# Two-layer decoder trunk: GpSimd's subtractions in the routing stage gated tile by tile on VectorE's searches, other steps moved between chunks

**Profile.** One profiled execution on the slowest core, in us unless ns is written; L12 is line 12 of the kernel. 1 busy time (PEld: TensorE's weight loads), 2 busy tenths in 40 slices (PEclk: granted clock), 3 DMA queues, 4 the chain that ended last, 5 costly groups with the idle time before them and its releaser, 6 DMA issues. The chain is left out here.

```text
span 3742.6 us, 53812 instructions
## 1 busy us (share of the span) xinstructions
PE 3677.8 (98%) x20266; PEld 3263.2 (87%) x20266; DVE 2776.2 (74%) x4663; ACT 1489.8 (40%) x2178; POOL 1022.2 (27%) x654
## 2 busy tenths in 40 slices
PE   9999999999999999999999999999999999999999
PEld 7878888999999999888888787889999999998887
DVE  5256635499988888898762665365999798888997
ACT  2254522344663333333322545233447643333332
POOL 1000000264005555554100000002640065555541
PEclk9999999999999999999999999999999999999999
DMA  4312524354789999999732225243537899999996
GB/s 159 117 63 70 172 84 141 113 185 159 217 259 372 365 360 337 361 414 388 299 130 95 75 67 172 76 146 115 204 144 232 274 368 364 359 344 358 406 389 240
DMA packets 323829, 860.20 MB, mean 230 GB/s; under 512 B 21056, under 2 KB 119360, under 8 KB 298432
## 3 DMA queue, kind: packets, MB, share of 16 engines
q1 hardware_dynamic: 249920, 589.39, 44.2%
q0 software_dynamic: 73728, 268.47, 18.8%
HBM read 763.41 MB, written 94.37 MB: 229 GB/s over the span
## 5 line engine op out<-in xcount | busy, mean ns | idle before, releaser
L97 PE MATMUL bank<-xT_low,u_high 128*128 128x384 f32 (+1 forms) x2144 | 731.6, 341 | 16.0 <-DVEq L2112 9.5
L99 PE MATMUL bank<-xT_high,u_low 128*128 128x384 f32 (+1 forms) x2144 | 725.3, 338 | 0.0
L98 PE MATMUL bank<-xT_high,u_high 128*128 128x384 f32 (+1 forms) x2144 | 725.2, 338 | 0.0
L97 PE MATMUL bank<-v_low,w_high 128*128 128x512 f32 x1536 | 598.2, 389 | 0.5 <-DVE v_low L2139 0.4
L99 PE MATMUL bank<-v_high,w_low 128*128 128x512 f32 x1536 | 598.1, 389 | 0.0
L98 PE MATMUL bank<-v_high,w_high 128*128 128x512 f32 x1536 | 598.0, 389 | 0.0
L1332 POOL DMA_INDIRECT far_rows<-peer_u_rows_dram,far_index x256 | 375.4, 1466 | 687.2 <-DVE far_dots L1338 633.8
L1264 POOL TENSOR_TENSOR u_low<-merged,u_high 128x1024 fp32r<-128x1024 f32 x96 | 244.1, 2556 | 1089.8 <-ACT u_high L1259 1089.8
L1332 POOL DMA_INDIRECT far_rows<-peer_v_dram,far_index x256 | 384.3, 1501 | 340.1 <-DVE x_far L1356 291.7
L2051 ACT ACTIVATE v_high<-v_raw 128x1024 fp32r<-128x1024 f32 x256 | 257.2, 1052 | 457.3 <-PE bank L99 411.0
L97 PEld LDWEIGHTS bank<-xT_low,u_high 128*128 128x128 f32 x2144 | 405.5, 189 | 22.9 <-DVEq L2112 10.1
(11 more groups left out here) (453 smaller groups left out, 6776.0 us busy)
## 6 DMA issues: line engine op xcount, KB each, us to landing
merged<-peer_u_dram SPq DMA_DIRECT2D x128, 1024.0 KB, 7.6
v_raw<-peer_v_dram SPq DMA_DIRECT2D x128, 1024.0 KB, 8.9
gates_scratch<-stage SPq DMA_DIRECT2D x24, 2048.0 KB, 8.7
G<-gates_scratch SPq DMA_DIRECT2D x64, 768.0 KB, 8.0
hidden_scratch<-ahead_hid SPq DMA_DIRECT2D x72, 384.0 KB, 2.8
hid<-hidden_scratch SPq DMA_DIRECT2D x36, 768.0 KB, 8.2
mg_raw<-w_merge_dram SPq DMA_DIRECT2D x28, 768.0 KB, 4.2
merged<-w_in_dram SPq DMA_DIRECT2D x20, 1024.0 KB, 6.1
```

The source lines that it names most:

```text
L97: nc.tensor.matmul(out, lh, rl, start=first, stop=False)
L98: nc.tensor.matmul(out, lh, rh, start=False, stop=False)
L99: return nc.tensor.matmul(out, ll, rh, start=False, stop=last)
```

**Timings so far.**

- time, median of 3: 3747.03 us (3746.65 to 3747.12)
- profiled execution: its time, its span: 3744.28 us, 3742.6 us
- TensorE (PE) busy: 3677.8 us, 98%
- VectorE (DVE) busy: 2776.2 us, 74%
- ScalarE (ACT) busy: 1489.8 us, 40%
- GpSimd (POOL) busy: 1022.2 us, 27%
- granted TensorE clock, mean: 0.996

**Computes.**

```python
def peer_ffn(x, wq, keys, u_tab, v_tab):
    q = jnp.einsum('td,dn->tn', xt, wq).reshape(T, PEER_HEADS, 2, PEER_HALF)
    s1 = jnp.einsum('thd,hkd->thk', q[:, :, 0], keys[0])
    s2 = jnp.einsum('thd,hkd->thk', q[:, :, 1], keys[1])
    v1, i1 = lax.top_k(s1, PEER_TOPK)
    v2, i2 = lax.top_k(s2, PEER_TOPK)
    cand = (v1[..., :, None] + v2[..., None, :]).reshape(T, PEER_HEADS, PEER_TOPK * PEER_TOPK)
    cidx = (i1[..., :, None] * PEER_N_KEYS + i2[..., None, :]).reshape(T, PEER_HEADS, PEER_TOPK * PEER_TOPK)
    top_s, pos = lax.top_k(cand, PEER_TOPK)
    eidx = jnp.take_along_axis(cidx, pos, axis=-1)
    gate = jax.nn.softmax(top_s, axis=-1)
    ...
    hidden = jax.nn.gelu(jnp.einsum('td,thkd->thk', xb, u_tab[eb]))
    return jnp.einsum('thk,thkd->td', gb * hidden, v_tab[eb])
```

**Change tried.** GpSimd waits before the low halves of chunks 10, 19, 27 and 36 for a counter that VectorE raises at the start of each tile and once after the last. The scores, exponentials and transposes stand at fixed chunks, earlier than before, and the first gathers stand before chunk 19. The work itself is the same.

```diff
--- before.py
+++ after.py
@@ -1392,17 +1392,14 @@
         taken = sem("rt_taken")
         chain = sem("rt_chain")
         ahead = HiddenAhead(nc, a, layer, ctx, sb, sem, bank, x, u, load_next, "rt", 0, AHEAD_ROUTE, "sp")
+        searching = sem("rt_searching")
         LEAD = 2
-
-        PER_TILE = EC * AHEAD_ROUTE // NT
-        EXP_AT = 3 * PER_TILE // 4
-
-        TURN_AT = PER_TILE // 2
-
-        def chunks(step, eng, t, start, stop):
-
-            for chunk in range(PER_TILE * t + LEAD + start, min(PER_TILE * t + LEAD + stop, EC * AHEAD_ROUTE)):
-                step(eng, chunk // EC, chunk % EC)
+        CHUNKS = EC * AHEAD_ROUTE
+        SCORE_AT = {4: 1, 13: 2, 22: 3}
+        TURN_AT = {25: 1, 34: 2, 44: 3}
+        EXP_AT = {9: 0, 18: 1, 26: 2, 35: 3}
+        LOW_AFTER = {10: 2, 19: 3, 27: 4, 36: 5}
+        GATHER_AT = 19
 
         with nc.Block() as block:
 
@@ -1415,11 +1412,13 @@
             @block.gpsimd
             def _(pool):
                 pool.sem_inc(ahead.u_low, 4)
-                for chunk in range(EC * AHEAD_ROUTE):
-                    ahead.low(pool, chunk // EC, chunk % EC)
-                    if chunk == PER_TILE + 2:
+                for chunk in range(CHUNKS):
+                    if chunk == GATHER_AT:
                         for m in range(RING):
                             far.gather(pool, m)
+                    if chunk in LOW_AFTER:
+                        pool.wait_ge(searching, LOW_AFTER[chunk])
+                    ahead.low(pool, chunk // EC, chunk % EC)
                 ahead.low_for_next(pool, 0)
 
             @block.tensor
@@ -1448,18 +1447,13 @@
                 score(0)
                 for c in range(LEAD):
                     ahead.multiply(pe, 0, c)
-                for t in range(NT - 1):
-                    chunks(ahead.multiply, pe, t, 0, 2)
-                    score(t + 1)
-                    chunks(ahead.multiply, pe, t, 2, TURN_AT)
-                    if t > 1:
-                        turn(t - 1, 4 * t + 12)
-                    chunks(ahead.multiply, pe, t, TURN_AT, PER_TILE)
-                chunks(ahead.multiply, pe, NT - 1, 0, TURN_AT)
-                turn(NT - 2, 4 * NT + 4)
-                chunks(ahead.multiply, pe, NT - 1, TURN_AT, PER_TILE)
+                for chunk in range(LEAD, CHUNKS):
+                    if chunk in SCORE_AT:
+                        score(SCORE_AT[chunk])
+                    if chunk in TURN_AT:
+                        turn(TURN_AT[chunk], 4 * NT + 4)
+                    ahead.multiply(pe, chunk // EC, chunk % EC)
                 ahead.multiply_for_next(pe, 0)
-                turn(NT - 1, 4 * NT + 4)
 
             @block.scalar
             def _(act):
@@ -1507,19 +1501,16 @@
                     ahead.high(act, 0, c)
                 for c in range(LEAD):
                     gelu_and_next(act, 0, c)
-                for t in range(NT):
-                    chunks(gelu_and_next, act, t, 0, 2)
-                    if t + 1 < NT:
-                        keep_scores(t + 1)
-                    chunks(gelu_and_next, act, t, 2, TURN_AT)
-                    if t > 1:
-                        keep_pairs(t - 1)
-                    chunks(gelu_and_next, act, t, TURN_AT, EXP_AT)
-                    exponentials(t)
-                    chunks(gelu_and_next, act, t, EXP_AT, PER_TILE)
+                for chunk in range(LEAD, CHUNKS):
+                    if chunk in SCORE_AT:
+                        keep_scores(SCORE_AT[chunk])
+                    if chunk in TURN_AT:
+                        keep_pairs(TURN_AT[chunk])
+                    if chunk in EXP_AT:
+                        exponentials(EXP_AT[chunk])
+                    gelu_and_next(act, chunk // EC, chunk % EC)
                 for c in range(1, SPLIT_AHEAD):
                     ahead.high_for_next(act, c)
-                keep_pairs(NT - 1)
 
             @block.vector
             def _(dve):
@@ -1527,6 +1518,7 @@
                 link = make_link(dve, chain)
                 for t in range(NT):
                     dve.wait_ge(sc_ready, 4 * t + 8)
+                    V.engine_nop().then_inc(searching, 1)
                     link(V.memset(total[:], 0.0))
                     for n in range(N_LISTS):
                         ins = V.max(best[:, n, 0:8], sc[:, n, :])
```

**Predicted.** TensorE was taken to bound the routing stage. At least 11 us standing still plus 5 us coupling, less about 2 us at the end, made 14 us per layer, 28 us for two: 3774 us, range 3761 to 3786.

**Effect.** Change in run time: +1.6%.

The changed kernel takes 3808.72 us (median of 5, 3804.19 to 3811.99) against 3747.03 us: ratio 1.0163, 95% interval 1.0151 to 1.0174, 61.7 us more, or 30.8 us for each of the two layers. The forecast was 3774 us, with a range that ended at 3786 us.

The account below looks back on a forecast made before the run.

Parts of the forecast that it names:

- four tiles at 42.5 us: Routing stage: VectorE's least tile time, against 55 us before; four end at 888.4 us, so TensorE stands still at least 11 us per layer.
- the coupling: Routing stage: transposes before chunks 25 and 34, low halves 9 and 18, exponentials in the first two tiles; together 5 us.
- 2 us at the end: End of the routing stage: the last wait and part of the handover go, about 2 us gained per layer.
- the tail of the tile: End of VectorE's tile, 12.25 us undisturbed in the last tile; low halves of chunks 9 and 18 still run into it.
- The other side: VectorE's tile takes 40 us beside idle GpSimd, signals come just in time, only end waits vanish: 3743 us; faster 0.04, same 0.07.

**Why the kernel became slower, and why the prediction was too small.**

**The main cause.** The new schedule allots VectorE 8 or 9 chunks of TensorE's work for a tile of tokens, 37 to 41 us (24 matmuls 0.173 us apart make a chunk, 3.8 us a score block). A tile takes VectorE 46.5 to 47.9 us. TensorE, which bounded the stage, stands still for the difference, four times in each layer, at the gates (GpSimd's four waits for VectorE): 4.54 + 3.99 + 6.67 + 7.50 = 22.7 us in the first layer, 22.8 us in the second. After the stops its clock is granted at half, and the slow matmuls lose 8.2 us more. The end of the stage gives back 2.5 us (two waits of 1.28 and 2.00 us before became one of 0.77 us). That is 28.4 us of the 30.8 us that a layer lost; the next stage's first matmul starts 30.1 us later than before, 0.5 us of which were there when the stage began. The rest, about 2 us, was not traced. The first gathers, moved to before chunk 19, did not hold the line: GpSimd was done with them at 807.25 us and then waited 6.1 us at its gate.

**The direction was right.** It was forecast that TensorE must wait at chunk 36 for VectorE's fourth tile, since four tiles at 42.5 us end later than 36 chunks. They did: the last gate opened at 907.1 us, where TensorE unhindered was to reach chunk 36 at 879.5 us. With VectorE's masked copies left out (5.3 us a tile) the gate opened at 897.3 us and the kernel took 3784.35 us instead of 3808.72 us.

**What failed first: the coupling was sized at 5 us and was 18 us.** For a layer the prediction added 11 us, by which four tiles of 42.5 us come too late, and 5 us for the coupling, that is for what VectorE and TensorE still wait for each other and for collisions with GpSimd that the gates leave; it took off 2 us at the end. 42.5 us was a least time, and 5 us above it for all four tiles was too little: they took 188.1 us instead of 170. In the first layer VectorE waited 1.84 and 3.04 us for exponentials and 1.85 us for transposes, 6.7 us together. The first exponentials stood, before any stop, behind a high half that waited 2.0 us for its load of u; the other two waits stood behind chunks that a stop and the slow clock had delayed, and shrank to 0.21 and 0.34 us with the clock kept. Two index operations of the first tile, 0.45 us, had been left out. The remaining 10.9 us are operations stretched beside GpSimd's subtractions. The prediction had GpSimd collide only with the tail of the tile. But after a gate the loads of u also start late, since a buffer comes free only with the gated subtraction (ScalarE waited 11.9 us for one load), so subtractions slid on to the sums that form the candidate pairs: 2.86 and 2.75 us in the last tile, against 0.69 and 0.53 us undisturbed. These are the rows of VectorE's groups after, 714 to 975 us (count, then busy us and mean ns):

```profile
L1539 DVE TENSOR_TENSOR cand<-best 128x512 f32<-128x512 f32 x4 | 7.0, 1762 | 0.0
L1542 DVE TENSOR_TENSOR cand<-best 128x384 f32<-128x384 f32 x4 | 4.4, 1092 | 0.0
L1569 DVE SCALAR_TENSOR_TENSOR rankf<-rankf 128x128 f32<-128x128 f32 x4 | 3.4, 838 | 0.0
L1537 DVE CAST lists<-best_ix 128x256 f32<-128x256 uint32 x4 | 2.8, 693 | 0.1
L1560 DVE TENSOR_TENSOR pgate<-top 128x128 f32<-128x128 f32 x4 | 2.4, 612 | 2.0 <-PE bank L1442 1.9
```

The Trainium skill, "SBUF — State Buffer", section "SBUF: two separate sides", says that a VectorE instruction with two SBUF inputs and a GpSimd instruction that reads SBUF lock one pair of ports against each other, for the whole instruction of whichever started first. The trace agrees: a two-input subtraction of VectorE that takes 0.29 us in the third tile began at 749.30 us in the first, 0.97 us after one of GpSimd's of 2.39 us had begun, and took 1.57 us, until 0.15 us after that one's end.

**What failed second: the clock was missing from the sum.** The prediction counted TensorE's stops and not what follows them. The clock fell to half of its 2.4 GHz after stops of 4.0 to 7.5 us. With throwaway matmuls in the stops, and all waits kept, the kernel took 3793.71 us: 15.0 us of the 61.7 us were the clock, 7.5 us in each layer. More than half of that, 4.2 us, reached the end through VectorE, whose last tile ended that much earlier with the clock kept, and so it is part of the 18 us above; about 1.8 us are the slow matmuls behind the last gate. In the prediction's terms the runs give 11 + 18 + 1.8 - 2.5 = 28 us for a layer, where 14 us were forecast. The Trainium skill, "TensorE: Matmul & The Clock Gate", Part 1, says that an idle array's clock is gated to 1.2 GHz and that activity gives it back; the traces agree (granted 0.50 for 5 us after the first stop).

**What the change meant to gain, it gained, off the path.** VectorE's busy time fell by 64 us, and its tiles from 55 us (49 us for the last) to 47 us. But before the change TensorE had 12 chunks and a score block to a tile, 54 us, and only the last transposes waited, 1.28 us. There was nothing on the path to win, as forecast.

**The gates were not the only fault, as the prediction had it.** With the gates taken out and the steps left at their earlier places the kernel took 3810.18 us, as much as with them: ScalarE, in order, stood 18.0 us before a score copy and 22.8 us before exponentials that VectorE was not ready for, and TensorE stood 10.4 and 14.7 us behind it. With three gates 12 chunks apart and the steps at their old places it took 3747.59 us, no more than before (ratio 1.0006, 0.9997 to 1.0016). So the runs lay the loss on the short distance between the steps, whether a gate or the order of instructions enforces it; the distance alone, with all else kept, was not varied.

**The other side.** That a tile takes 40 us beside a gated GpSimd was given as the way to no loss; no tile of the changed kernel came under 46.5 us.

**What to carry to other kernels.**

Before steps of a slower engine are tied to places in a faster engine's order, set the slower engine's period with all its waits, not its least time, against the work between the places; what is missing becomes idle time of the engine that bounds the stage, whether a semaphore or the order of instructions makes it wait. Relief of an engine off the path is worth nothing until its slack is turned into work. To the stops of TensorE add the slow restarts, which here were a third of the stops again (8.2 us to 22.7 us in a layer).

**What the runs showed of the hardware beyond what was expected.**

Whether a stop cost the clock did not go by its length alone. With the masked copies left out, a stop of 2.54 us left the clock at 1.00, but one of 2.67 us in the same run was followed by ten matmuls of 384 columns 0.32 us apart instead of 0.173 us. In the changed kernel stops of 4.54, 3.99, 6.67 and 7.50 us were followed by 17, 17, 10 and 12 of them. In the kernel before, ten began 1.3 us after two waits of 1.28 and 2.00 us with three transposes between them. TensorE's timeline with the masked copies left out:

```profile
857.76 0.66 PE L97 MATMUL bank<-xT_low,u_high 128*128 128x384 f32 x1 [2.67 <-POOL u_low L1264]
```

VectorE's searches did not suffer beside GpSimd: MAX8 over 128 elements took 273 to 297 ns in all 128 cases of one line, before as after, while two-input operations of 0.3 to 0.7 us grew to as much as 2.9 us.
